# Memory keys and values as split products, and another order of the first stage and of the expert gather

## The chip, the cores and the metric

The kernel runs on one core of one Trainium2 chip. The metric is device time in microseconds (us) of one launch. Five engines work side by side, each through its own list of instructions in order: PE (TensorE, matrix products into the eight banks of PSUM), DVE (VectorE), ACT (ScalarE), POOL (GpSimd) and SP (SyncE, which here only issues transfers). They wait for one another by semaphores. Times inside an execution are counted from its first instruction.

## What is computed

A decoder layer on 256 tokens of width 1024, in float32. Cut to what matters:

```python
h = rms_norm(x); z = h @ W_in              # one projection, cut by columns
A = dilated_mixture_attention(zq, zk, zv)  # 3 groups of 4 heads
B = rwkv7_time_mix(zr)                     # recurrence over tokens, 8 heads
# C: attention of the tokens into 256 memory tokens
k, v = jnp.split(rms_norm(mem) @ w_mem_kv, 2, axis=-1)
k = rms_norm(k, k_gain); sc = q @ k.T * scale; C = softmax(sc) @ v
x = x + (sum of sigmoid(h W_g + b) * (branch @ W_b)) @ W_out
x = x + moe_ffn(rms_norm(x))               # 32 experts, 4 of them for each token
```

## The kernel before

Tokens lie in two tiles of 128 (`NT`), the width in eight chunks of 128 (`KC`). The first part of the launch, up to about 490 us, makes the three branches; then come the 32 experts, whose weights of 12 MB each stream from memory through eight slots of 2 MB and two more that are filled ahead.

**Order.** The list `ORDER` (line 91) names the stages of the first part. Every engine walks through it and does its own share of each stage. So a stage that stands earlier in the list stands earlier on all engines, and an engine that waits in a stage does nothing of the next.

- `rz` 0 to 3: the columns of branch B; `normm`: norm of the memory tokens; `lora`, `kk`, `bonus`, `tilde`, `tok`, `L`, `inv_a`, `inv_b`, `seq`, `gn`: branch B.
- `ck`, `cv`: memory keys and values; `cq`: memory queries; `ckq_T`: their transposes; `attn_s`, `attn_t` with 3: branch C.
- `aq`, `ak`, `av` with g: queries, keys and values of group g of branch A; `attn_s` (scores and softmax) and `attn_t` (transposed probabilities times values) with g: its attention. `gates`: sigmoid gates and merge.

**Split products.** A product with weights of `W_in` is made as three products of a faster number type (fp32r): operand = high part + low part, and hi·hi + hi·lo + lo·hi are summed in PSUM. The tokens' parts are `h_hi`, `h_lo`. The weights come in loads of 1 MB into three raw slots, and each load is two "quarters". For a quarter ACT copies the weights into `w_hi` (`high_parts`), DVE subtracts that from the weights into `w_lo` (`low_parts`), and PE multiplies (`channel_quarter`, 24 products of 256 columns, or `token_quarters`, four quarters of 12 products of 512 columns). There is room for four quarters, so ACT and DVE run at most four ahead of PE; each stage asks for its own four and the three behind them when ACT or DVE comes to it, and a stage without weights asks for three quarters ahead:

```python
n, q = quarters(st, arg), FIRST_QUARTER[(st, arg)]
if n:
    low_parts(q + (n if st in ("cq", "aq", "ak", "av") else 1) + QUARTERS - 1)
if st in stages:
    stages[st](arg)
if not n and st not in ("vec", "normx"):
    low_parts(q + QUARTERS - 1)
```

SP loads a raw slot again once the quarters in it are split. The memory's keys and values alone are plain float32 products (`memory_tiles`, line 547) with `memT`, straight from the raw slots.

**Banks.** `claim` hands out the eight banks in turn; a bank is claimed again only when its content of eight claims ago has been read out (`drained`).

**Experts.** `two_experts` (line 950) is PE's list for two experts j and j+1: first products, gathered tokens (`gather`, the token rows of the next two experts, into bank `XG`), second products into bank `YB`, and the weighted sum back (`scatter`). DVE's share is `expert` (line 1413), ACT's `two_experts` (line 1766).

Of the kernel before, what the change touches and what calls it, by code (L numbers as in the profile page):

```python
# [40 lines left out]
P = 128  # L41
# [43 lines left out]
for _n, _c in (("ident", 128), ("jblk", 128), ("amask", NG * 256), ("strict", CH), ("incl", CH), ("level", LEVELS * CH),  # L85
# [6 lines left out]
         ("kk", 0), ("ck", 0), ("bonus", 0), ("tilde", 0), ("cv", 0), ("tok", 0), ("cq", 0), ("ckq_T", 0), ("attn_s", 3), ("L", 0), ("attn_t", 3), ("gates", (2, 0)), ("inv_a", 0), ("gates", (2, 1)), ("inv_a", 1), ("gates", (2, 2)), ("inv_b", 1),  # L92
         ("gates", (2, 3)), ("inv_a", 2), ("aq", 0), ("inv_b", 2), ("ak", 0), ("inv_a", 3), ("av", 0), ("inv_b", 3),
         ("attn_s", 0), ("inv_a", 4), ("attn_t", 0), ("inv_b", 4), ("aq", 1), ("inv_a", 5), ("ak", 1), ("inv_b", 5),
         ("av", 1), ("seq", 0), ("attn_s", 1), ("seq", 1), ("attn_t", 1), ("seq", 2), ("aq", 2), ("seq", 3), ("ak", 2),
# [8 lines left out]
def quarters(stage, arg):  # L104

    return {"rz": 4 if arg != 3 else 2, "cq": 4, "aq": 4, "ak": 4, "av": 4, "gates": 2}.get(stage, 0)


def weight_loads():
# [5 lines left out]
    lasts = {"ck": 5, "cv": 5, "gates": 3.3, "L": 4.5, "tok": 3, "attn_s": 3, "attn_t": 3, "inv_a": 1, "inv_b": 2, "seq": 2}  # L115
    out, free, held, now, q, after = {}, [-9.0] * RAW, [-1] * RAW, 0.0, 0, -1
    for i, (st, a) in enumerate(ORDER):
# [24 lines left out]
PLAIN = ("mk", "mv", "wb")  # L142
# [17 lines left out]
def build(nc, A, out):  # L160
    ctx = ExitStack()
    with ctx:
# [27 lines left out]
        A1 = sb("A1", [P, 6, 1024])  # L190
        PY = sb("PY", [P, 4096])
# [252 lines left out]
        def _(pe):  # L444
# [62 lines left out]
            def token_quarters(kind, idx, q0, halfway=None):  # L507

                tiles = [claim(kind, *idx, t) for t in range(NT)]
                for q in range(q0, q0 + 4):  # L510
                    pe.wait_ge(S("w_lo_ready"), q + 1)
                    hi, lo = part_quarter(w_hi, q), part_quarter(w_lo, q)
                    for t, bank in enumerate(tiles):
                        for k in range(2):
                            kc, ts_ = 2 * (q - q0) + k, slice(t * P, (t + 1) * P)
                            mm(bank[:, :], h_hi[:, kc, ts_], hi[:, k, :], start=(kc == 0), stop=False)  # L516
                            mm(bank[:, :], h_hi[:, kc, ts_], lo[:, k, :], start=False, stop=False)  # L517
                            ins = mm(bank[:, :], h_lo[:, kc, ts_], hi[:, k, :], start=False, stop=(kc == KC - 1))  # L518
                        if q == q0 + 3:
                            done(ins, kind)  # L520
# [26 lines left out]
            def memory_tiles(kind, weight):  # L547

                tiles = [claim(kind, t) for t in range(NT)]
                for h in range(2):  # L550
                    w = raw(pe, (weight, 0, h))
                    for t, bank in enumerate(tiles):
                        for k in range(4):
                            kc = 4 * h + k
                            ins = mm(bank[:, :], memT[:, kc, t * P:(t + 1) * P], w[:, k * W:(k + 1) * W],  # L555
                                     start=(kc == 0), stop=(kc == KC - 1))
                        if h:
                            done(ins, kind)

# [390 lines left out]
            def two_experts(r, g, j):  # L950
# [8 lines left out]
                first_product(r, g, j + 1)  # L959
                pe.wait_ge(S("act_ready"), k + 1)  # L960
# [3 lines left out]
                gather(r, g, j + 1)  # L964
# [30 lines left out]
            pe.wait_ge(S("y_last"), 1)  # L995
# [6 lines left out]
        def _(dve):  # L1002
# [75 lines left out]
            def normx(_):  # L1078
# [290 lines left out]
            for i, (st, arg) in enumerate(ORDER):  # L1369
                stage_no[0] = i  # L1370
# [715 lines left out]
```

## Time and profile before

| | us |
|---|---|
| median of 3 runs | 1408.31 |
| the runs | 1407.87 to 1409.65 |
| the profiled execution, its own time | 1407.13 |
| its span, first to last instruction | 1405.3 |
| PE busy | 1311.4 |
| DVE busy | 490.0 |
| ACT busy | 294.5 |
| mean transfer rate over the span | 331 GB/s |

The profiled execution's own time is 1.8 us above its span and 1.2 us below the median of the runs. Busy is the sum over the whole span, with stages of very different limits in it.

### The profile page before, as it was taken

The numbers are of one execution on the slowest core, as the hardware profiler recorded it, in microseconds if no ns is written. First come the engines' busy times: TensorE is split into PE (matmuls) and PEld (weight loads), VectorE is DVE, ScalarE is ACT, GpSimd is POOL, SyncE is SP. The second block draws the span as 40 slices with busy tenths as digits, with TensorE's granted clock in tenths as the row PEclk, the third lists the DMA queues.
The fourth block names the chain that finished last, engine by engine and source line by source line (L and its number), as shares of the span: only waits on it lengthen the run. The fifth ranks groups of instructions, "written<-read, shape, count | busy, mean of one in ns | idle before, by whom it ended". The sixth has DMA issues, their size and how long they took to land.

```text
span 1405.3 us, 20336 instructions
## 1 busy us (share of the span) xinstructions
PE 1311.4 (93%) x8281; PEld 706.4 (50%) x8281; DVE 490.0 (35%) x898; ACT 294.5 (21%) x609; POOL 69.2 (5%) x114
## 2 busy tenths in 40 slices
PE   5998998989999999999999998999999999989997
PEld 5857887877898543433433333333333333333332
DVE  5565455454743332322322322223222232222322
ACT  5544335433631111111110100101000000000001
POOL 0011123211100000000000000000000000000000
PEclk9999999999999999999999999999999999999999
DMA  9333333313377999999999999999999999999996
GB/s 294 121 103 109 121 122 120 121 62 107 107 266 248 396 376 428 427 427 427 428 428 429 428 430 429 427 430 427 429 429 428 430 427 429 428 429 429 427 429 278
DMA packets 70084, 464.74 MB, mean 331 GB/s; under 512 B 6254, under 2 KB 26440, under 8 KB 45320
## 3 DMA queue, kind: packets, MB, share of 16 engines
q1 hardware_dynamic: 69508, 459.61, 80.1%
q10 hardware_dynamic: 516, 4.28, 0.8%
q8 instruction: 43, 0.70, 0.2%
q14 instruction: 17, 0.14, 0.0%
HBM read 462.83 MB, written 1.05 MB: 330 GB/s over the span
## 4 chain that ended last, share of the span: by engine, by line
PE 60%; DMA 35%; DVE 2%; ACT 1%; issue 1%; POOL 0%; SPq 0%; DVEq 0%; ACTq 0%; POOLq 0%
DMA ring<-in_exp_w 24%; PE bank L921 15%; DMA PY<-in_exp_w 10%; PE bank L944 8%; PE bank L603 4%; PE bank L791 3%; PE bank L893 3%; PE bank L881 3%; PE bank L501 3%; PE bank L502 3%; PE bank L503 3%; PE bank L516 2%; PE bank L518 2%; PE bank L517 2%; PE bank L801 2%; PE bank L555 2%
## 5 line engine op out<-in xcount | busy, mean ns | idle before, releaser
L921 PE MATMUL bank<-ring,merged 128*64 128x512 f32 x1504 | 334.5, 595 | 21.1 <-DMA ring<-in_exp_w 21.1
L921 PEld LDWEIGHTS bank<-ring,merged 128*64 128x64 f32 x1504 | 105.3, 137 | 244.6 <-issue 203.4
L1411 DVE TENSOR_TENSOR x<-x,bank 128x512 f32<-128x512 f32 x128 | 82.0, 682 | 355.6 <-PE bank L893 355.6
L1507 ACT ACTIVATE A<-bank 128x512 f32<-128x512 f32 x90 | 52.3, 598 | 467.0 <-PE bank L921 444.2
L1022 DVE TENSOR_TENSOR w_lo<-ring,w_hi 128x1024 fp32r<-128x1024 f32 x78 | 96.6, 1246 | 91.2 <-ACT w_hi L1507 91.2
L944 PE MATMUL bank<-ring,gains 128*64 128x512 f32 x480 | 109.4, 597 | 15.2 <-DMA ring<-in_exp_w 14.5
L1436 DVE TENSOR_TENSOR A<-bank,ajunk 128x512 f32<-128x512 f32 x48 | 32.9, 685 | 259.6 <-PE bank L900 259.6
L1507 ACT ACTIVATE w_hi<-ring 128x1024 fp32r<-128x1024 f32 x78 | 81.7, 1060 | 102.3 <-PE bank L518 65.1
L501 PE MATMUL bank<-h_hi,w_hi 128*128 128x256 f32 x304 | 90.0, 296 | 1.9 <-DVE h_lo L1092 1.9
L503 PE MATMUL bank<-h_hi,w_lo 128*128 128x256 f32 x304 | 86.0, 283 | 0.0
L502 PE MATMUL bank<-h_lo,w_hi 128*128 128x256 f32 x304 | 85.9, 283 | 0.0
L1507 ACT ACTIVATE const<-bank 128x512 f32<-128x512 f32 (+1 forms) x65 | 31.8, 489 | 238.9 <-PE bank L936 122.7
L944 PEld LDWEIGHTS bank<-ring,gains 128*64 128x64 f32 x480 | 33.2, 136 | 80.8 <-issue 64.4
L893 PE MATMUL bank<-const 64*128 64x512 f32 x256 | 72.3, 641 | 0.0
L881 PEld LDWEIGHTS bank<-const,xn 128*128 128x128 f32 x544 | 63.3, 192 | 13.8 <-issue 13.8
L881 PE MATMUL bank<-const,xn 128*128 128x128 f32 x544 | 67.8, 278 | 0.7 <-DVE const L1338 0.7
L944 PE MATMUL bank<-ring,A 128*64 128x512 f32 x288 | 67.8, 602 | 0.0
L921 PE MATMUL bank<-PY,merged 128*64 128x512 f32 x256 | 58.2, 596 | 7.5 <-DMA PY<-in_exp_w 7.5
L516 PE MATMUL bank<-w_hi,h_hi 128*128 128x512 f32 x160 | 64.5, 403 | 0.0
L921 PE MATMUL bank<-A,merged 128*64 128x512 f32 x256 | 58.0, 594 | 6.7 <-DMA A<-in_exp_w 6.7
L518 PE MATMUL bank<-w_hi,h_lo 128*128 128x512 f32 x160 | 62.6, 391 | 0.0
L517 PE MATMUL bank<-w_lo,h_hi 128*128 128x512 f32 x160 | 62.6, 391 | 0.0
(272 smaller groups left out, 1468.6 us busy)
## 6 DMA issues: line engine op xcount, KB each, us to landing
ring<-in_exp_w SPq DMA_DIRECT2D x142, 2048.0 KB, 33.1
PY<-in_exp_w SPq DMA_DIRECT2D x23, 2048.0 KB, 33.3
A<-in_exp_w SPq DMA_DIRECT2D x23, 2048.0 KB, 33.4
ring<-in_w_in SPq DMA_DIRECT2D x39, 1024.0 KB, 5.3
ring<-in_w_branch SPq DMA_DIRECT2D x6, 1024.0 KB, 5.2
ring<-in_w_mem_kv SPq DMA_DIRECT2D x4, 1024.0 KB, 5.1
EA<-in_exp_w ACTq DMA_DIRECT2D x2, 2048.0 KB, 10.6
EA<-in_exp_w SPq DMA_DIRECT2D x2, 2048.0 KB, 15.1
```

Source lines behind the costliest of these rows:

```text
L501: mm(bank[:, 0:T], hi[:, kc, :], h_hi[:, kc, :], start=(kc == 0), stop=False)
L502: mm(bank[:, 0:T], hi[:, kc, :], h_lo[:, kc, :], start=False, stop=False)
L503: ins = mm(bank[:, 0:T], lo[:, kc, :], h_hi[:, kc, :], start=False, stop=(kc == KC - 1))
L516: mm(bank[:, :], h_hi[:, kc, ts_], hi[:, k, :], start=(kc == 0), stop=False)
L517: mm(bank[:, :], h_hi[:, kc, ts_], lo[:, k, :], start=False, stop=False)
L518: ins = mm(bank[:, :], h_lo[:, kc, ts_], hi[:, k, :], start=False, stop=(kc == KC - 1))
L881: ins = mm(bank[:, kc % 4 * 2 * CAP:(kc % 4 + 1) * 2 * CAP], xn[:, t, kc * P:(kc + 1) * P], G[:, t, :], start=(t == 0), stop=(t == NT - 1))
L893: mm((C0, C1)[half][:, :], GTw[s, t * P:(t + 1) * P], ysb[s, :], start=True, stop=True).then_inc(S("c_filled"), 1)
L921: ins = mm(bank[hs, :], xgT[:, j // 2, kc, j % 2 * CAP:(j % 2 + 1) * CAP], w[:, row * 2 * D + c * W:row * 2 * D + (c + 1) * W], start=(kc ...
L944: ins = mm(YB[hs, :], actT[j % 2][:, (2 * c + s) * CAP:(2 * c + s + 1) * CAP], w[:, c * D + half * W:c * D + (half + 1) * W], start=(s + c ...
L1022: tt(part_quarter(w_lo, q), raw_quarter(dve, q), part_quarter(w_hi, q).bitcast(F32), ALU.subtract).then_inc(S("w_lo_ready"), 1)
L1507: return a.activation(o, i, ACT.Copy)
```

## The change

Memory keys and values become split products: `ck` and `cv` use `token_quarters` with `mem_hi` and `mem_lo`, new parts of the normed memory tokens, which ACT copies and DVE subtracts in `normm`; their eight quarters of weights are split by ACT and DVE like all others (86 quarters in all instead of 78), and the raw slots are free again after the split. `cq` stands before `tok`. `aq` 1 stands between `inv_a` 4 and `inv_b` 4, with `attn_t` 0 behind them. `aq` 2 stands before `seq` 1, and `ak` 2 before `seq` 3; DVE alone walks through another list, `VECTOR_ORDER`, in which the split of these weights comes first, then `seq`, then the norm of the heads. SP issues six small row transfers before its first weight load, not behind it. With the experts, PE gathers for the odd expert before its second products, and DVE reads that gather earlier. At the end PE waits for ACT's last copies themselves, not for an extra ACT instruction behind them.

```diff
-... ("tilde", 0), ("cv", 0), ("tok", 0), ("cq", 0), ("ckq_T", 0), ...
+... ("tilde", 0), ("cv", 0), ("cq", 0), ("tok", 0), ("ckq_T", 0), ...
-... ("attn_s", 0), ("inv_a", 4), ("attn_t", 0), ("inv_b", 4), ("aq", 1), ("inv_a", 5), ("ak", 1), ("inv_b", 5),
-... ("av", 1), ("seq", 0), ("attn_s", 1), ("seq", 1), ("attn_t", 1), ("seq", 2), ("aq", 2), ("seq", 3), ("ak", 2),
+... ("attn_s", 0), ("inv_a", 4), ("aq", 1), ("inv_b", 4), ("attn_t", 0), ("inv_a", 5), ("ak", 1), ("inv_b", 5),
+... ("av", 1), ("seq", 0), ("attn_s", 1), ("aq", 2), ("seq", 1), ("attn_t", 1), ("seq", 2), ("ak", 2), ("seq", 3),
+VECTOR_ORDER = list(ORDER)
+for _early, _late in ((("aq", 2), ("seq", 1)), (("ak", 2), ("seq", 3))):
+    _i = VECTOR_ORDER.index(_early)
+    VECTOR_ORDER[_i:_i + 2] = [("split", _early), _late, _early]
...
             def ck(_):
-                for t in range(NT):
-                    for half in range(2):
-                        drained(pe, "mT", t, half)
-                memory_tiles("ck", "mk")
+                pe.wait_ge(S("mem_lo_ready"), 2 * NT)
+                token_quarters("ck", (), FIRST_QUARTER[("ck", 0)], rows=(mem_hi, mem_lo))
 
             def cv(_):
-                memory_tiles("cv", "mv")
+                token_quarters("cv", (), FIRST_QUARTER[("cv", 0)], rows=(mem_hi, mem_lo))
...
                 first_product(r, g, j + 1)
+                gather(r, g, j + 1)
                 pe.wait_ge(S("act_ready"), k + 1)
                 second_product(gq, j, 0, range(4))
                 turn_both(k + 1)
                 second_product(gq, j, 1, range(4))
-                gather(r, g, j + 1)
                 pe.wait_ge(S("act_ready"), k + 2)
                 pe.wait_ge(S("y_evac"), k + 2)
...
-            pe.wait_ge(S("y_last"), 1)
+            pe.wait_ge(S("y_evac"), E + 1)
+            pe.wait_ge(S("gt_evac"), E + 1)
...
             def normm(_):          # DVE
                 scaled("mem", memx, memx, "memn_ready", 2)
                 turned("mT", "mem_norm", memT)
+                for t in range(NT):
+                    for half in range(2):
+                        cols = (slice(None), slice(4 * half, 4 * half + 4), slice(t * P, (t + 1) * P))
+                        dve.wait_ge(S("token_hi_ready"), 5 + 2 * t + half)
+                        tt(mem_lo[cols], memT[cols], mem_hi[cols].bitcast(F32), ALU.subtract).then_inc(S("mem_lo_ready"), 1)
...
+            def normm(_):          # ACT
+                for t in range(NT):
+                    for half in range(2):
+                        cols = (slice(None), slice(4 * half, 4 * half + 4), slice(t * P, (t + 1) * P))
+                        drained(act, "mT", t, half)
+                        copy(mem_hi[cols], memT[cols]).then_inc(S("token_hi_ready"), 1)
...
-                if n == 1:
+                if n == 0:
                     for row in list(ROWS)[1::2]:
                         sp.dma_start(row_tile(row), row_source(row)).then_inc(S("rows_landed"), 16)
```

What this makes of ACT's list between the last columns of branch B (`ring<-bank,omm`) and the first function of `lora` (a table load, then the tanh of `ring`), before:

```order
L1571 ACTIVATE ring<-bank,omm 128x256 x4
L1575 ACT_TABLE_LOAD
L1575 ACTIVATE ring<-ring 64x256
L1576 ACT_TABLE_LOAD
L1576 ACTIVATE ring<-ring 128x256
```

and of the change:

```order
L1513 ACTIVATE w_hi<-ring 128x1024
L1577 ACTIVATE ring<-bank,omm 128x256
L1513 ACTIVATE w_hi<-ring 128x1024
L1577 ACTIVATE ring<-bank,omm 128x256
L1513 ACTIVATE mem_hi<-merged 128x4x128 x4
L1588 ACT_TABLE_LOAD
L1588 ACTIVATE ring<-ring 64x256
```

Three of the keys' four quarters are now copied between the last columns, and the four copies into `mem_hi` stand ahead of `lora`.

DVE's list from the end of `kk` (`EA<-ring,vecT`) over `ck` (the norm of the heads, with `rst` and `gains`), `bonus` and `tilde` to the norm of `cq`, before:

```order
L1139 SCALAR_TENSOR_TENSOR EA<-ring,vecT 128x256 x4
L1163 SCALAR_TENSOR_TENSOR A<-bank,rst,gains 128x128 x8
L1146 TENSOR_TENSOR ring<-bank,ring 128x512 x2
...
L1155 TENSOR_TENSOR ring<-ring,EA 128x1024
L1022 TENSOR_TENSOR w_lo<-ring,w_hi 128x1024 x7
L1163 SCALAR_TENSOR_TENSOR A<-bank,rst,gains 128x128 x8
```

and of the change:

```order
L1138 SCALAR_TENSOR_TENSOR EA<-ring,vecT 128x256 x4
L1016 TENSOR_TENSOR w_lo<-ring,w_hi 128x1024 x4
L1162 SCALAR_TENSOR_TENSOR A<-bank,rst,gains 128x128 x8
L1145 TENSOR_TENSOR ring<-bank,ring 128x512 x2
...
L1154 TENSOR_TENSOR ring<-ring,EA 128x1024
L1016 TENSOR_TENSOR w_lo<-ring,w_hi 128x1024 x8
L1162 SCALAR_TENSOR_TENSOR A<-bank,rst,gains 128x128 x8
```

The keys' last quarter is split only after `kk` is done, and the values' last quarter only after `tilde`.

DVE's list in the last two steps of the recurrence (`seq` 2 and 3: two copies of a bank into `ring`, then the state) and the two head norms of group 2, before:

```order
L1273 COPY ring<-bank 128x256
L1275 COPY ring<-bank 128x256
...
L1022 TENSOR_TENSOR w_lo<-ring,w_hi 128x1024 x4
L1163 SCALAR_TENSOR_TENSOR A<-bank,rst,gains 128x128 x8
L1273 COPY ring<-bank 128x256
L1275 COPY ring<-bank 128x256
...
L1283 COPY ring<-bank 128x4x64
L1022 TENSOR_TENSOR w_lo<-ring,w_hi 128x1024 x4
L1163 SCALAR_TENSOR_TENSOR A<-bank,rst,gains 128x128 x8
```

and of the change:

```order
L1272 COPY ring<-bank 128x256
L1274 COPY ring<-bank 128x256
...
L1282 COPY ring<-bank 128x4x64
L1016 TENSOR_TENSOR w_lo<-ring,w_hi 128x1024 x4
L1272 COPY ring<-bank 128x256
L1274 COPY ring<-bank 128x256
L1279 TENSOR_TENSOR ring<-ring,bank 128x256
L1280 TENSOR_TENSOR ring<-ring,ePT 128x256
L1282 COPY ring<-bank 128x4x64
L1162 SCALAR_TENSOR_TENSOR A<-bank,rst,gains 128x128 x8
```

The head norm of `ak` 2 stands behind `seq` 3 on DVE, and that of `aq` 2 no longer between `seq` 2 and `seq` 3.

## Rows read from the trace of the kernel before

**Rows 1.** The page: busy tenths and GB/s in 40 slices of 35.1 us.

```profile
PE   5998998989999999999999998999999999989997
GB/s 294 121 103 109 121 122 120 121 62 107 107 266 248 396 376 428 427 427 427 428 428 429 428 430 429 427 430 427 429 429 428 430 427 429 428 429 429 427 429 278
```

**Rows 2.** SP's waits: us in total, times, longest; L1937 issues expert pieces.

```profile
SPq L1937 <- PE bank L921: 491.5, 122, 13.1
```

**Rows 3.** Timeline, start: start us, us, engine line, [idle before <- what ended it].

```profile
1.65 0.43 SPq L1978 DMA_DIRECT2D ring<-in_w_in  x1
...
4.49 0.38 SPq L1971 DMA_DIRECT2D A<-in_norm_ffn  x1
...
11.25 0.38 PE L464 MATMUL bank<-const,A 90*128 90x90 f32 x1 [11.25 <-DMA A<-in_norm_ffn]
```

**Rows 4.** Transfers issued in the first 24 us: size, us from issue to landing.

```profile
const<-in_consts ACTq DMA_DIRECT2D x1, 64.0 KB, 4.2
```

**Rows 5.** Timeline around the norm of the memory tokens and `lora`.

```profile
60.16 1.28 ACT L1575 ACT_TABLE_LOAD   x1
...
62.14 2.48 DVE L1074 TENSOR_TENSOR merged<-bank,vecT 128x512 f32<-128x512 f32 x4
...
63.70 2.59 PE L545 MATMUL bank<-ring,EA 64*128 64x256 f32 x12 [0.29 <-issue]
```

**Rows 6.** The page: the splits of a quarter (busy, mean ns, idle before).

```profile
L1022 DVE TENSOR_TENSOR w_lo<-ring,w_hi 128x1024 fp32r<-128x1024 f32 x78 | 96.6, 1246 | 91.2 <-ACT w_hi L1507 91.2
...
L1507 ACT ACTIVATE w_hi<-ring 128x1024 fp32r<-128x1024 f32 x78 | 81.7, 1060 | 102.3 <-PE bank L518 65.1
```

**Rows 7.** Chain that ended last: products of the memory keys, then `bonus`.

```profile
70.53 13.73 PE bank L555 x32
84.27 1.72 PE bank L596 x4
```

**Rows 8.** One stage of split products, `aq` 0, as a window (PE busy first, clock third from last).

```profile
190.84:201.90 11.06, 11.06 (x52) 8.93 (x48) 4.90 (x4) 5.87 (x13) 1.75 (x2) 1.00 0.89 314
```

**Rows 9.** Timeline of DVE: last instructions of `kk` and of `tilde`.

```profile
79.89 1.67 DVE L1139 SCALAR_TENSOR_TENSOR EA<-ring,vecT 128x256 f32<-128x256 f32 x4
...
93.81 1.22 DVE L1155 TENSOR_TENSOR ring<-ring,EA 128x1024 f32<-128x1024 f32 x1
```

**Rows 10.** Timeline: PE's waits in `attn_t` 0, `seq` 1, `seq` 3; one head norm on DVE.

```profile
245.66 1.97 PE L744 MATMUL bank<-const,PY 128*128 128x128 f32 x8 [3.25 <-ACT PY L1644]
...
306.03 0.90 PE L603 MATMUL bank<-ring,EA 64*64 64x64 f32 x20 [2.41 <-DVE ring L1273]
...
331.69 1.13 DVE L1163 SCALAR_TENSOR_TENSOR A<-bank,rst,gains 128x128 f32<-128x128 f32 x4 [1.62 <-POOL rst L1814]
...
334.65 1.33 PE L603 MATMUL bank<-ring,EA 64*64 64x64 f32 x20 [2.73 <-DVE ring L1273]
```

**Rows 11.** Windows: length, busy PE, PEld, DVE, ACT, POOL, PE's granted clock, DMA.

```profile
116.40:122.30 5.90, 2.37 (x17) 1.64 (x15) 2.93 (x9) 3.76 (x16) 2.40 (x4) 1.00 0.30 104
122.30:125.60 3.30, 3.23 (x8) 2.63 (x9) 0.69 (x1) 0.00 (x0) 0.00 (x0) 0.50 0.02 5
245.20:248.50 3.30, 2.84 (x14) 2.85 (x15) 0.00 (x0) 3.17 (x8) 0.00 (x0) 0.50 0.00 0
306.60:310.00 3.40, 3.40 (x68) 3.35 (x63) 1.07 (x3) 1.17 (x6) 0.00 (x0) 0.50 0.02 5
333.90:340.70 6.80, 6.05 (x84) 5.67 (x85) 3.33 (x8) 0.00 (x0) 1.92 (x6) 0.50 0.01 2
```

**Rows 12.** Timeline of the last expert and the end.

```profile
1382.52 3.65 PE L944 MATMUL bank<-ring,gains 128*64 128x512 f32 x16 [0.21 <-DMA ring<-in_exp_w]
...
1386.11 2.05 PE L881 MATMUL bank<-const,xn 128*128 128x128 f32 x16
...
1388.09 1.94 PE L944 MATMUL bank<-ring,A 128*64 128x512 f32 x8
...
1398.62 0.20 ACT L1507 ACTIVATE negh<-negh 128x1 f32<-128x1 f32 x1
```

More of the change, by code:

```diff
@@ L91 @@
 ORDER = [("vec", 0), ("normx", 0), ("rz", 0), ("angle", 0), ("rz", 1), ("rz", 2), ("rz", 3), ("normm", 0), ("kk_raw", 0), ("lora", 0),
-         ("kk", 0), ("ck", 0), ("bonus", 0), ("tilde", 0), ("cv", 0), ("tok", 0), ("cq", 0), ("ckq_T", 0), ("attn_s", 3), ("L", 0), ("attn_t", 3), ("gates", (2, 0)), ("inv_a", 0), ("gates", (2, 1)), ("inv_a", 1), ("gates", (2, 2)), ("inv_b", 1),
+         ("kk", 0), ("ck", 0), ("bonus", 0), ("tilde", 0), ("cv", 0), ("cq", 0), ("tok", 0), ("ckq_T", 0), ("attn_s", 3), ("L", 0), ("attn_t", 3), ("gates", (2, 0)), ("inv_a", 0), ("gates", (2, 1)), ("inv_a", 1), ("gates", (2, 2)), ("inv_b", 1),
          ("gates", (2, 3)), ("inv_a", 2), ("aq", 0), ("inv_b", 2), ("ak", 0), ("inv_a", 3), ("av", 0), ("inv_b", 3),
-         ("attn_s", 0), ("inv_a", 4), ("attn_t", 0), ("inv_b", 4), ("aq", 1), ("inv_a", 5), ("ak", 1), ("inv_b", 5),
-         ("av", 1), ("seq", 0), ("attn_s", 1), ("seq", 1), ("attn_t", 1), ("seq", 2), ("aq", 2), ("seq", 3), ("ak", 2),
+         ("attn_s", 0), ("inv_a", 4), ("aq", 1), ("inv_b", 4), ("attn_t", 0), ("inv_a", 5), ("ak", 1), ("inv_b", 5),
+         ("av", 1), ("seq", 0), ("attn_s", 1), ("aq", 2), ("seq", 1), ("attn_t", 1), ("seq", 2), ("ak", 2), ("seq", 3),
          ("gn", 0), ("gn2", 0), ("av", 2), ("attn_s", 2), ("gates", (1, 0)), ("gates", (1, 1)), ("gates", (1, 2)),
@@ L104, in quarters @@
 def quarters(stage, arg):
-    return {"rz": 4 if arg != 3 else 2, "cq": 4, "aq": 4, "ak": 4, "av": 4, "gates": 2}.get(stage, 0)
+    return {"rz": 4 if arg != 3 else 2, "ck": 4, "cv": 4, "cq": 4, "aq": 4, "ak": 4, "av": 4, "gates": 2}.get(stage, 0)
 def weight_loads():
-    lasts = {"ck": 5, "cv": 5, "gates": 3.3, "L": 4.5, "tok": 3, "attn_s": 3, "attn_t": 3, "inv_a": 1, "inv_b": 2, "seq": 2}
+    lasts = {"gates": 3.3, "L": 4.5, "tok": 3, "attn_s": 3, "attn_t": 3, "inv_a": 1, "inv_b": 2, "seq": 2}
     out, free, held, now, q, after = {}, [-9.0] * RAW, [-1] * RAW, 0.0, 0, -1
@@ L139, in weight_loads @@
     return out
-PLAIN = ("mk", "mv", "wb")
+PLAIN = ("wb",)
 RAW = 3
@@ L190, in build @@
         A1 = sb("A1", [P, 6, 1024])
+        with ExitStack() as until_experts:
+            mem_hi, mem_lo = part("mem_hi", [P, KC, T]), part("mem_lo", [P, KC, T])
         PY = sb("PY", [P, 4096])
@@ L545, in lora @@
                         done(mm(claim(kind, p)[:, 0:T], lhs, rhs, start=True, stop=True), kind)
[L547 to L558, printed above, removed]
             def heads_turn(kind, srckind, src):
@@ L1368, in _ @@
                       "seq": seq, "gn": gn, "gn2": gn2, "wo": wo}
-            for i, (st, arg) in enumerate(ORDER):
-                stage_no[0] = i
+            for st, arg in VECTOR_ORDER:
+                if st == "split":
+                    stage_no[0] = ORDER.index(arg)
+                    low_parts(FIRST_QUARTER[arg] + quarters(*arg) + QUARTERS - 1)
+                    continue
+                stage_no[0] = ORDER.index((st, arg))
                 n, q = quarters(st, arg), FIRST_QUARTER[(st, arg)]
                 if n:
-                    low_parts(q + (n if st in ("cq", "aq", "ak", "av") else 1) + QUARTERS - 1)
+                    low_parts(q + (n if st in ("ck", "cv", "cq", "aq", "ak", "av") else 1) + QUARTERS - 1)
                 if st in stages:
@@ L1452, in expert @@
                 tt(act_, lin_, sig, ALU.mult).then_inc(S("act_ready"), 1)
-                gathered(r, g, j)
                 if j % 2:
                     add_back(n, 0)
+                else:
+                    gathered(r, g, j)
                 add_back(n, 1)
@@ L1709, in gn2 @@
                     a.activation(s, s, ACT.Exp, scale=-0.5).then_inc(S("roots_ready"), 2)
-            stages = {"vec": vec, "normx": normx, "angle": angle, "rz": rz, "lora": lora, "kk": kkn, "ck": ck, "cv": cv, "cq": cq,
+            stages = {"vec": vec, "normx": normx, "normm": normm, "angle": angle, "rz": rz, "lora": lora, "kk": kkn, "ck": ck, "cv": cv, "cq": cq,
                       "ckq_T": ckq_T, "tilde": tilde, "attn_s": attn_s, "attn_t": attn_t, "outA": lambda _: outs(2), "gates": gates,
@@ L1795, in _ @@
                     serve(r)
-            copy(negh[:, 0:1], negh[:, 0:1]).then_inc(S("y_last"), 1)
         @block.gpsimd
```

21 lines of the change are left out of this document (12 added, 9 removed).

## The prediction, made before the changed kernel ran

> **What bounds the kernel now.** The page's slices come first [rows 1]: PE is busy at nine tenths nearly everywhere, and from slice 16 on, about 530 us, the transfers run at 427 to 430 GB/s to the end, a ceiling. So there are two regimes. Up to about 490 us PE's own list decides, with few gaps; behind that the stream of expert weights does, and a gap of PE there costs nothing. The two are tied: SP's waits show that expert pieces are issued when PE has used up a slot, 491.5 us of waiting on line 921 alone [rows 2]. The stream therefore starts at a time set by PE's first part and then lasts its bytes over a fixed rate. A microsecond won on PE ahead of 490 us should be won at the end; one won among the experts is lost, except in the tail behind the last bytes. I read the first part by PE's waits in the timeline, and then by windows for the clock.
>
> **The start.** PE's first instruction waits until 11.25 us for a row transfer issued at 4.49, which lies on SP's queue behind the first weight load of 1.65 [rows 3]; the norm of x and the first products hang on it. Now the last row is issued at about 4.1, only 0.43 us earlier, but with no megabyte ahead of it; the load itself leaves 2.8 us later, and ACT needs it for the first quarter. The one small transfer here with nothing ahead of it on its queue took 4.2 us [rows 4]: 4.1 + 4.2 would let PE begin at 8.3, a gain of 3.0. With the rows on ACT's own queue as late as before, or the weights late, it is 0. I take 1.8, a little over the middle.
>
> **Keys and values.** 32 instructions of float32 take 13.73 us for the keys [rows 7] and the same for the values. A stage of 48 split products took 11.06 us [rows 8], at 1.00 of the clock, as before. The gain is 2 x 2.67 = 5.3 us. But the operands must be made, and where they are made counts.
>
> ACT's four copies into `mem_hi` stand ahead of `lora`. DVE delivers the four tiles in 62.14 to 64.62 [rows 5]. A copy of 512 is not in the rows with this source; by the quarter's 1060 ns for 1024 [rows 6] it is between half of that and all; I take half, 0.55, as width halves. The last then ends at 65.2. From there ACT's two table loads, tanh and sigmoid lie ahead of PE's `lora` as before, when the first table load began at 60.16 and `lora` at 63.70, 3.54 us later [rows 5]. So `lora` starts at 68.75: **+5.05**. PE has nothing else to do there. DVE's four subtractions (half of 1246 ns each [rows 6], 2.5 us) lie within that wait.
>
> Three of the keys' quarters are split ahead; the fourth waits on DVE behind the whole of `kk`. Before, `kk` ended on DVE at 81.56 [rows 9], 11.0 us after PE's last product for it at 70.53 [rows 7]. PE does three quarters in 8.3 us (three fourths of 11.06); DVE needs 11.0 + 1.25 for the split: PE stands **3.95** us. The values repeat it: their fourth quarter waits for `tilde`, whose end was at 95.03 [rows 9], 10.76 us after the keys' products had ended at 84.27 [rows 7]; 10.76 + 1.25 against 1.72 for `bonus` and 8.3 for three quarters gives **2.0**. The splits of the other quarters (1.06 on ACT, 1.25 on DVE each) are hidden behind quarters of 2.77 on PE; without that cover each would cost the 2.3.
>
> `cq` ahead of `tok` lets DVE and POOL norm the queries while PE is busy with `tok`. Before, PE worked 2.37 of the 5.90 us from 116.40 [rows 11]; of these 3.5 idle us I leave the last 0.8 (ACT's last transpose copy), a gain of **2.7**.
>
> **The clock.** Behind the waits of the first part PE's granted clock falls to 0.50, the lower of its two levels (1.2 of 2.4 GHz): four stretches, 3.3 to 6.8 us long, each behind 2.4 to 3.5 us of idle PE [rows 10, 11]. Half of the busy time in them is lost: 1.6, 1.4, 1.7 and 3.0. The first goes with the wait ahead of it, **-1.6**. The new waits of 5.05 and 3.95 are longer than all of these, so I add 1.4 for each, the least of the four, **+2.8**; the 2.0 is shorter and I add none. The Trainium skill, "TensorE: Matmul & The Clock Gate", section "What's actually happening", says that the throttled clock is the default state and activity releases it, which speaks against a change that puts idle time into a dense stretch; the trace agrees, 0.50 behind each of the four. By that rule the third wait would cost its 1.4 too, and the sum would be 1.4 us less of a gain.
>
> First stage together: 5.05 + 3.95 + 2.0 + 2.8 - 5.3 - 2.7 - 1.6 = **+4.2**, a loss. With no low clock at the new waits it is +1.4; with stretches of 6.8 us (3.0 each, three of them) it is 10.4.
>
> **Group 0.** PE stood 3.25 us in `attn_t` 0 for the softmax [rows 10] and then lost 1.4 at the lower clock. With `aq` 1 (11 us of PE) between, the probabilities are long ready. `aq` 1's own fourth quarter is now split behind the softmax: ACT is done with that at about 245.6 and has two copies of 512 columns to make, as much as a quarter, then 1.06 and DVE's 1.25 [rows 6] make 249.0. PE would start on `aq` 1 near 242 (245.66 less the wait) and need it 8.3 later, at 250.3: just there. In `attn_t` 0 two banks come free only with DVE's head norm, for which I take off 0.3. Gain 3.25 + 1.4 - 0.3 = **4.4** (4.7 without the banks, 3.4 if the quarter is 1 us late).
>
> **Group 2.** `seq` 1 waited 2.41 us and `seq` 3 2.73 us for a copy on DVE [rows 10], which stood behind the softmax and behind a head norm; 1.7 and 3.0 went to the clock [rows 11]. `aq` 2 now hides the softmax, and `VECTOR_ORDER` puts the head norms behind `seq`. Together 9.85. What is late next: in `attn_t` 1 the third transpose and the first product claim the two banks of `aq` 2, which DVE reads out only after `seq` 1, at 1.13 us each [rows 10]: of these 2.26 PE can fill about 0.5 with the transposes ahead, so it waits 1.8. And `gn` now stands right behind `seq` 3, so it waits for DVE's last two copies of 256 columns; by the head norm of 512 they make about another 1.13. Gain 9.85 - 1.8 - 1.13 = **6.9**; if both new waits bring a low clock of 1.7 it is 3.5, and 8.7 if the banks are free.
>
> **The experts and the tail.** With the odd gather ahead of the second products, PE must wait for ACT to empty `YB`, which the gather used to cover; that lies behind the stream, so it costs nothing: if PE were the limit it would be 0.7 a pair. At the end it counts. The second-last piece was used at 1382.52, with the wait on the transfer just over [rows 12]; at 428 GB/s [rows 1] the next 2 MB come 4.9 us later, at 1387.4. PE started on it at 1388.09, behind the gather of 2.05 [rows 12]. Now it can start at 1387.5, when `YB` is empty: 0.6. The small ACT instruction of 0.20 at the very end [rows 12] goes too. Gain **0.8**, between 0.2 and 1.0.
>
> **The sum.** -1.8 + 4.2 - 4.4 - 6.9 - 0.8 = -9.7. The profiled execution took 1407.13 with a span of 1405.3; it lies 1.2 below the median of the runs, 1408.31. So the profile should show a span of 1395.6, and the median 1408.31 - 9.7 = **1398.6 us**.
>
> **Rivals.**
> - *The first stage gets off lightly*: no low clock and a late quarter that still fits. Then it is +1.4 or less, with the start at 3.0: 1394. For it: three of the four low stretches lasted no more than 3.4 us [rows 11], and part of one can lie in the wait itself. Against it: the order on ACT and DVE leaves the waits themselves no way out. Chance 0.16.
> - *The first stage loses what the reordering wins back in part*: low clock of 6.8 us behind all three waits, +10.4, and new waits in `attn_t` 1: 1404 to 1405. For it: one wait of 2.73 did have 6.8 us behind it. Chance 0.12.
> - *The gain does not reach the end*: the stream's start hangs on transfers and not on PE, so only the tail is won, 1407.5. Against it: SP waits for PE's slots throughout [rows 2]. Chance 0.06.
> - *Slower*: PE never regains its clock between `lora` and the end of the values because each wait comes before it has risen. Its work there (twice the 2.59 of [rows 5], then 1.7 + 11.1 + 1.7 + 11.1 [rows 7, 8], in all 30.8 us) at half speed would add 30.7 less the 6 us of waits that it then fills and the 2.8 already counted: 22, so 1398.6 + 22 = 1420. It decides from the point where about 13 us of that work run at the lower clock beyond what I counted. The Trainium skill's rule on the clock above allows it. Against it: in all four stretches dense work followed and the clock came back within 6.8 us [rows 11]. Chance 0.05.
> - My forecast has 0.61.
>
> **The numbers.** What a measurement of this kernel can tell from no change is about 0.2%, 2.8 us, so faster means below 1405.5. Faster: the forecast, the first rival and nine tenths of the second, 0.88; the same: the third and the rest of the second, 0.07; slower 0.05. The range takes in the first two rivals, 1392 to 1405: below 1392 lies what needs every bound at its best (-3.0 + 1.4 - 4.7 - 8.7 - 1.0 = -16, 1392.3), and above 1405 the last two with 0.11.
>
> **What the profile will show.** PE's first instruction at 8 to 10 us; a wait of PE for ACT of about 5 us ahead of `lora`; waits for `w_lo` of about 4 us in `ck` and 2 in `cv`; stages `ck` and `cv` otherwise at 11.1 us; no waits over 1 us at `attn_t` 0, `seq` 1, `seq` 3; short ones in `attn_t` 1 and at `gn`; the clock at 0.50 in the first stage and at no place between 240 and 340 us. PE should then reach the first expert 9 us earlier than before, and the stream run at 428 GB/s from there. The forecast is wrong if the waits in the first stage are missing or grow over 10 us, or if PE reaches the experts earlier and the end does not follow.

## The result and the profile after

The changed kernel takes **1405.99 us** in the median of 15 runs (1402.23 to 1406.86), beside 1408.5 of the kernel before in 15 runs on the same chip (1406.51 to 1410.37). The ratio is 0.9981, with a 95% interval of 0.9974 to 0.9989: 2.7 us faster, where 9.7 were forecast and the range ended at 1405. By the prediction's own bound (faster below 1405.5) this counts as "the same", to which it gave 0.07. The profiled execution took 1406.08 with a span of 1404.2. Two of the 15 runs, at a mean granted clock of 0.994 and 0.995, took 1402.23 and 1403.15; the other 13, at 0.991 to 0.993, took 1405.49 to 1406.86. Ratios below are against the kernel before, run beside each kernel; "span" is that of the one profiled execution.

**The start.** First rows of SP's queue and PE's first instruction in the timeline of the changed kernel, which answer to [rows 3]:

```profile
3.45 0.29 SPq L1983 DMA_DIRECT2D A<-in_norm_ffn  x1
3.79 3.12 SPq L1990 DMA_DIRECT2D ring<-in_w_in  x3
...
8.15 0.38 PE L469 MATMUL bank<-const,A 90*128 90x90 f32 x1 [8.15 <-DMA A<-in_norm_ffn]
```

The last row lands 4.7 us behind its issue, not 6.8: PE starts 3.1 us earlier.

**Up to `lora`.** The timeline that answers to [rows 5], here with ACT's copies into `mem_hi` ahead of the table load:

```profile
60.02 2.42 ACT L1513 ACTIVATE mem_hi<-merged 128x512 fp32r<-128x512 f32 x4 [2.72 <-DVE merged L1068]
...
62.46 1.28 ACT L1588 ACT_TABLE_LOAD   x1
...
66.00 0.80 PE L551 MATMUL bank<-ring,EA 64*128 64x256 f32 x2 [5.43 <-issue]
```

PE's waits in the fourth quarter of the keys and of the values, from its timeline:

```profile
89.44 0.79 PE L522 MATMUL bank<-w_hi,mem_hi 128*128 128x512 f32 x1 [3.86 <-DVE w_lo L1016]
...
105.87 0.54 PE L522 MATMUL bank<-w_hi,mem_hi 128*128 128x512 f32 x1 [1.82 <-DVE w_lo L1016]
```

Windows (busy PE, PEld, DVE, ACT, POOL, PE's granted clock, DMA) over the four stretches at the lower clock, and over the place of the wait that `cq` should cover; they answer to [rows 11]:

```profile
65.23:75.47 10.24, 9.47 (x25) 4.72 (x26) 0.79 (x1) 5.30 (x14) 1.68 (x2) 0.50 0.00 0
89.12:92.53 3.41, 3.09 (x7) 2.48 (x8) 3.41 (x4) 0.12 (x1) 0.00 (x0) 0.50 0.54 164
106.19:109.60 3.41, 3.41 (x9) 2.63 (x8) 3.03 (x3) 0.60 (x1) 0.00 (x0) 0.50 0.76 223
116.40:122.30 5.90, 5.90 (x55) 4.77 (x56) 2.45 (x2) 3.78 (x17) 0.92 (x2) 1.00 0.75 237
...
365.60:369.01 3.41, 3.41 (x12) 2.78 (x11) 2.69 (x7) 1.52 (x8) 0.00 (x0) 0.50 0.65 229
```

The first of them covers `lora` whole: from 66.00 to 75.08 it takes 9.1 us, before from 63.70 to 68.66, 5.0 us. The place of the wait for the queries' norm, idle for 3.5 us before, is full.

**Groups 0 and 2.** PE's waits on DVE from 314 to 346 us, in total, times, longest; they answer to [rows 10]:

```profile
PE bank L694 <- DVE ring L1282: 1.0, 1, 1.0
PE bank L594 <- DVE ring L1272: 1.0, 3, 0.7
PE bank L735 <- DVE A L1162: 0.9, 1, 0.9
PE bank L753 <- DVE A L1162: 0.4, 1, 0.4
```

Those of 3.25, 2.41 and 2.73 are gone. Behind them PE waits in `attn_s` 2, as before, but this time with a low clock (the last window above):

```profile
364.28 4.24 PE L723 MATMUL bank<-A 128*128 128x128 f32 x16 [1.95 <-ACT A L1513]
```

**The stream.** Page of the changed kernel, GB/s in 40 slices (compare [rows 1]), then SP's wait that answers to [rows 2], then the window 580 to 600 us of before and of the changed kernel:

```profile
GB/s 296 150 60 122 91 151 121 114 101 89 120 248 275 391 379 427 402 427 426 428 429 428 429 428 429 428 428 428 429 427 428 429 427 429 428 429 428 428 428 281
```

```profile
SPq L1949 <- PE bank L912: 494.6, 122, 13.2
```

```profile
580.00:600.00 20.00, 20.00 (x102) 7.91 (x100) 7.79 (x15) 2.21 (x4) 0.00 (x0) 1.00 1.01 429
```

```profile
580.00:600.00 20.00, 19.26 (x92) 6.46 (x90) 7.11 (x14) 2.21 (x4) 0.00 (x0) 1.00 0.97 381
```

The stream starves once, for (429 - 381) / 429 x 20 = 2.2 us of bytes. PE reaches the first expert product at 490.02 instead of 493.23, and the span ends only 1.1 earlier. In the tail PE now starts on the second-last MB as it lands. From an earlier piece, at which PE waits for the stream in both kernels, to the end of the span it takes 31.8 us, and before 32.6 (before, then the changed kernel):

```profile
1372.73 3.65 PE L921 MATMUL bank<-PY,merged 128*64 128x512 f32 x16 [0.34 <-DMA PY<-in_exp_w]
```

```profile
1372.38 3.65 PE L912 MATMUL bank<-PY,merged 128*64 128x512 f32 x16 [0.34 <-DMA PY<-in_exp_w]
...
1387.14 1.94 PE L935 MATMUL bank<-ring,A 128*64 128x512 f32 x8 [0.94 <-DMA ring<-in_exp_w]
```

**Where the time went, by PE's timeline of both kernels:** start -3.1; from there to the first products of `L` +9.1 (first `L` product 127.62 before, 133.65 now); group 0 -4.6; group 2 -6.1 up to `attn_s` 2, then +1.7 there and just behind it, net -4.4; together -3.0, and -3.2 at the first expert. Among the experts +2.9, tail -0.8.

### The profile page after: what moved, and what is told of

Its sections match the earlier page's. It is cut to its first block, busy times and chain, and to the rows that moved or that the text cites. A ratio compares the mean times of both kernels' runs of the same rounds, so it can differ in the third digit from the quotient of the medians.

```text
span 1404.2 us, 20439 instructions
## 1 busy us (share of the span) xinstructions
PE 1309.7 (93%) x8313; PEld 710.3 (51%) x8313; DVE 500.7 (36%) x910; ACT 305.1 (22%) x620; POOL 69.3 (5%) x114
## 4 chain that ended last, share of the span: by engine, by line
PE 59%; DMA 35%; DVE 3%; issue 2%; ACT 1%; SPq 0%; POOL 0%; DVEq 0%; ACTq 0%
PE bank L912 16%; DMA ring<-in_exp_w 15%; DMA PY<-in_exp_w 10%; DMA A<-in_exp_w 10%; PE bank L935 7%; PE bank L594 4%; PE bank L782 3%; PE bank L522 3%; PE bank L884 3%; PE bank L523 3%; PE bank L524 3%; PE bank L506 3%; PE bank L507 3%; PE bank L508 3%; PE bank L872 2%; PE bank L792 2%
## 5 line engine op out<-in xcount | busy, mean ns | idle before, releaser
L1016 DVE TENSOR_TENSOR w_lo<-ring,w_hi 128x1024 fp32r<-128x1024 f32 x86 | 105.2, 1239 | 83.3 <-ACT w_hi L1513 83.3
L1513 ACT ACTIVATE w_hi<-ring 128x1024 fp32r<-128x1024 f32 x86 | 89.5, 1058 | 82.1 <-PE bank L524 50.5
L1408 DVE TENSOR_TENSOR merged<-bank,ffn_gain 128x512 f32<-128x512 f32 x34 | 23.4, 688 | 212.8 <-PE bank L872 212.8
L1513 ACT ACTIVATE const<-bank 128x512 f32<-128x512 f32 (+1 forms) x65 | 31.8, 489 | 219.6 <-PE bank L927 106.0
L935 PEld LDWEIGHTS bank<-ring,gains 128*64 128x64 f32 x480 | 31.8, 136 | 55.7 <-issue 53.9
```

The source lines that it names most:

```text
L935: ins = mm(YB[hs, :], actT[j % 2][:, (2 * c + s) * CAP:(2 * c + s + 1) * CAP], w[:, c * D + half * W:c * D + (half + 1) * W], start=(s + c ...
L1016: tt(part_quarter(w_lo, q), raw_quarter(dve, q), part_quarter(w_hi, q).bitcast(F32), ALU.subtract).then_inc(S("w_lo_ready"), 1)
L1513: return a.activation(o, i, ACT.Copy)
```

## The experiments

Each kernel was timed in five rounds against the kernel before. My theory: (a) the order on ACT and DVE, not the split products, makes the first stage longer, and the wait ahead of `lora` costs its low clock too; (b) the odd gather ahead of the second products delays the slots' release and starves the stream. The rivals: the loss belongs to the split itself; an earlier PE gives nothing at the end.

**e1_gather_back**: the changed kernel, gather in its old place (on DVE `gathered` too).

```diff
                 first_product(r, g, j + 1)
-                gather(r, g, j + 1)
...
                 second_product(gq, j, 1, range(4))
+                gather(r, g, j + 1)
```

> The changed kernel with the odd expert's gather put back behind the second products, on PE and on DVE; all else stays. Theory A (the earlier gather delays the second products, so SP gets their slots back 2 us late once, and the stream starves there by 2 to 3 us): the transfers' slice between 560 and 600 us goes from 402 back to about 427 GB/s, PE still reaches its first expert product at 490.1, and the median falls from 1405.99 by 2.9 less the 0.6 that the gather had won in the tail, to about 1403.7. Rival B (the stream's own start does not follow PE, the dip has another cause): the dip stays and the median is 1406 to 1406.6.

Measured: 1403.3 us, 0.9959 [0.9945, 0.9972] against 0.9981 of the change: 3 us won. SP's issues of expert pieces, here and then in the changed kernel:

```profile
570.66 0.33 SPq L1946 DMA_DIRECT2D PY<-in_exp_w  x1
580.98 16.71 SPq L1946 DMA_DIRECT2D ring<-in_exp_w  x4
```

```profile
570.39 0.33 SPq L1949 DMA_DIRECT2D PY<-in_exp_w  x1
582.84 15.54 SPq L1949 DMA_DIRECT2D ring<-in_exp_w  x4
```

From one issue to the next 10.3 us, as before the change (572.64 to 582.96), with the gather ahead 12.45: later by 2.1, a gather. PE's chain of the changed kernel shows it ahead of the product that frees the slot, and a gap of 0.74 that it used to cover:

```profile
577.08 1.98 PE bank L872 x16
579.06 3.58 PE bank L935 x16
582.65 1.02 PE bank L891 x8
583.67 3.58 PE bank L935 x16
587.25 0.74 issue
```

The window from 580 to 600 us is at 423 GB/s. Theory A holds.

**e2_gather_only**: the kernel before with the same move alone.

```diff
                 first_product(r, g, j + 1)
+                gather(r, g, j + 1)
...
                 second_product(gq, j, 1, range(4))
-                gather(r, g, j + 1)
```

> The kernel before with the odd gather alone moved ahead of the second products, on PE and on DVE. Theory A: PE reaches the first expert at 493.3 as before, a slice near 560 to 600 us falls to about 400 GB/s, and the end comes 2.9 less 0.6 later, 1410.8 beside 1408.5. Rival B: no dip, and only the tail's 0.6 are won, 1407.9.

Measured: 1409.92 beside 1409.22, 1.0009 [1.0000, 1.0018], so no gain, and at the median less loss than expected (in the profiled execution it is there, see the table below). The window from 580 to 600 shows the dip in a kernel that differs in nothing else:

```profile
580.00:600.00 20.00, 19.26 (x97) 7.49 (x97) 7.80 (x15) 2.06 (x4) 0.00 (x0) 1.00 0.99 376
```

**e3_mem_plain**: the changed kernel with plain float32 products of keys and values.

```diff
-PLAIN = ("wb",)
+PLAIN = ("mk", "mv", "wb")
...
-                token_quarters("ck", (), FIRST_QUARTER[("ck", 0)], rows=(mem_hi, mem_lo))
+                memory_tiles("ck", "mk")
```

> The changed kernel with keys and values of the memory as plain float32 products again (their quarters, splits and copies gone); the new order, the rows at the start and the gather stay. Theory A (the first stage's loss of 9.1 us is the split's: 5.2 and 3.9 and 1.8 of waits, 4.1 and 1.4 and 1.6 of low clock, less 5.3): the waits ahead of lora and in the keys and values are gone, the first stage is 13.4 us shorter than in the changed kernel, PE reaches the first expert at 477, and the median is 1392.8. Rival B (the end does not follow an earlier PE, since the loss among the experts grows with the lead): PE at 477 but 1400 or more. Rival C (the first stage's low clock comes anyway, from the order): PE not earlier than 483, 1399.

Measured: 1400.85, 0.9939 [0.9925, 0.9952]; PE at the first expert at 486.67. Theory A missed by 8 us, and C came nearest. The timeline of PE shows new waits in `cq`, each with a stretch of low clock:

```profile
100.62 0.77 PE L522 MATMUL bank<-w_hi,h_hi 128*128 128x512 f32 x1 [2.98 <-DVE w_lo L1031]
...
110.22 0.78 PE L522 MATMUL bank<-w_hi,h_hi 128*128 128x512 f32 x1 [2.58 <-DVE w_lo L1031]
```

**e4_hi_late**: the changed kernel, ACT's copies behind `lora`'s tanh and sigmoid, DVE's subtractions behind `kk_raw`.

```diff
                 a.activation(wag[:, 1, :], wag[:, 1, :], ACT.Sigmoid).then_inc(S("wlo_ready"), 1)
+                mem_highs()
...
                         ins.then_inc(S("kk_raw"), 1)
+                mem_lows()
```

> The changed kernel with ACT's four copies into mem_hi behind the tanh and sigmoid of lora, and DVE's four subtractions behind kk_raw; the products stay split. Theory A (the copies ahead of the table load make the wait of 5.2 us ahead of lora, and that wait the low clock of 10.2 us): no wait over 1 us ahead of lora, no low clock over it, PE reaches the first expert 6 to 9 us earlier, near 483, and the median is about 1399. Rival B (the work is only moved: PE waits as long in kk or at the first quarter of the keys for the late mem_lo): the waits of the first stage sum to what they did, 1404 to 1406.

Measured: 1397.03, 0.9915 [0.9901, 0.9928]; 9 us for a place in ACT's list. `lora` follows the transposes at once, and PE reaches the first expert at 481.02, 9.0 earlier than in the changed kernel:

```profile
58.65 3.20 PE L482 MATMUL bank<-const,A 128*128 128x128 f32 x16 [1.81 <-DVE A L1059]
61.78 0.80 PE L551 MATMUL bank<-ring,EA 64*128 64x256 f32 x2
```

Theory A holds for the wait. The clock was at 0.50 only from 59.21 to 62.62, over the transposes (3.20 us for 1.97) and the first of `lora`. At `attn_s` 2 PE is 7.3 us earlier; the other 1.7 of the 9.0 are there because `attn_s` 2 kept its clock in this execution, and no run shows that the copies' place decides that.

**e5_plain_tok**: e3 with `tok` ahead of `cq` as before the change.

```diff
-         ... ("cv", 0), ("cq", 0), ("tok", 0), ...
+         ... ("cv", 0), ("tok", 0), ("cq", 0), ...
```

> The plain float32 products of the run before this one, now with tok ahead of cq again, so that of the change only the start, groups 0 and 2, the gather and the tail are left. Theory A (in the run with plain products the queries' weights came late because the plain weights hold their slots up to the end of the values: 2.98 and 2.58 us of waiting in cq, and two stretches of low clock; with tok ahead that is covered): no wait for w_lo in cq, attn_s 3 begins at about 119.5 in place of 126.2, the first expert product at about 480, the median falls from 1400.85 to 1394.5. Rival B (these waits are of the plain products and not of the order): the waits stay in cq, and the median is within 2 us of 1400.85.

Measured: 1397.22, 0.9912 [0.9897, 0.9927]. The waits in `cq` are gone, `attn_s` 3 begins at 120.9 and the first expert at 481.8; 3.6 of the 6.4 us that were expected came; the clock was at 0.50 for 6.8 us from 118.5, over `attn_s` 3. A holds in its place and not in size. This kernel is the change without the split and without the move of `cq`, and is 9.7 us faster than the change (0.9981 - 0.9912 = 0.0069): these two cost that, together with the low clock at `attn_s` 2, which this execution did not have.

**e6_fourth_early**: the changed kernel, the fourth quarters split at the end of `lora` and of `bonus`, on both engines.

```diff
-                    low_parts(q + QUARTERS - 1)
+                    low_parts(q + QUARTERS - (st not in ("lora", "bonus")))
```

> The changed kernel with the fourth quarter of the keys split ahead of kk, and the fourth of the values ahead of tilde, on ACT and on DVE; nothing else. Theory A (the two waits of 3.9 and 1.8 us and the low clock behind each are of this order alone): both waits are gone, the first expert product comes 7 to 8.6 us earlier than 490.1, and the median is about 1398. Rival B (the wait moves on: to cq, whose first quarters are still split behind tilde, or to bonus, which needs kk's end): the waits at w_lo or in bonus sum to over 3 us, 1402 to 1404. The wait of 5.2 us ahead of lora stays in both.

Measured: 1402.36, 0.9948 [0.9933, 0.9962]. The two waits went; 1.08 in `bonus` and 1.92 in `cq` came, nearly the 3 us that B named, and the clock was at 0.50 from 60.0 to 77.0 in this execution. PE reached the first expert at 485.73, 4.3 earlier, where A had 7 to 8.6. Rival B, whose range holds the median.

**e7_hi_late_back**: e4 and e1 together.

> The kernel with the late copies into mem_hi (1397.0) and the odd gather back behind the second products. Theory A (each costs by itself: the copies at lora, the gather in the stream): no slice under 415 GB/s behind 520 us, median 1394.3. Rival B (the stream's dip costs nothing when PE comes early, since SP is ahead by then): 1397 to 1398.

Measured: 1394.66, 0.9898 [0.9883, 0.9913]. No slice but the last is under 415 GB/s behind 520 us; 2.4 us won on e4. Theory A holds.

**e8_best**: e7, the fourth quarters early, and the queries' first splits ahead of `tilde` on DVE.

```diff
+VECTOR_ORDER.insert(VECTOR_ORDER.index(("tilde", 0)), ("split", ("cv", 0)))
```

> All repairs in one: the copies into mem_hi behind the tanh and sigmoid of lora, the fourth quarters early, the first three quarters of the queries ahead of tilde on DVE, and the odd gather back behind the second products; the products of keys and values stay split. Theory A (the split itself wins 5.3 us once it waits for nothing): no wait over 1 us and no low clock in keys, values and queries; the first expert product 9 us earlier than the 481.0 of the run with late copies, at about 472, median 1384 to 1386. Rival B (tilde, now later on DVE, makes tok wait, or the clock falls elsewhere): a wait in tok of 3 us or more, 1390 or more. Rival C (the stream has a limit of its own ahead of the first expert, which an earlier PE meets): PE waits for a transfer at the first experts, and the end gains less than 3 us on the late copies with the gather back.

Measured: **1388.12**, 0.9853 [0.9839, 0.9866], the fastest kernel here. PE's groups from 66.87 to 104.4 us show one wait, for `kk`'s end in `bonus`, and none in keys, values and queries (the clock is 1.00 up to 348 us):

```profile
L525 PE MATMUL bank<-w_hi,mem_lo 128*128 128x512 f32 x32 | 12.7, 396 | 0.0
...
L588 PE MATMUL bank<-EA,const 128*128 128x512 f32 x4 | 2.0, 618 | 1.8 <-DVE EA L1142 1.8
```

Taking these waits away wins 6.5 us on e7, where 9 were expected. What the split itself gives is in PE's timeline: from start to start the values take 93.50 - 81.86 = 11.64 us and the keys 11.8, in place of 13.73 each:

```profile
81.86 0.80 PE L523 MATMUL bank<-w_hi,mem_hi 128*128 128x512 f32 x1
...
93.50 0.39 PE L523 MATMUL bank<-w_hi,h_hi 128*128 128x512 f32 x1
```

**e9_warm_lora**: the changed kernel with idle PE filled by transposes of which nothing is used.

```diff
+                first = claim("lw", 0)
+                for _ in range(44):
+                    nc.tensor.transpose(first[:, 0:P], ident, ident)
                 pe.wait_ge(S("lora_landed"), 48)
```

> The changed kernel with 44 transposes of the identity (about 5.0 us of PE's time, into a bank that lora overwrites) ahead of PE's wait in lora; they compute nothing that is used. The wait's end does not move. Theory A (the low clock over lora comes from PE standing idle for 5.4 us): PE is idle there for less than 1 us, the granted clock is 1.00 over lora, lora lasts 5.0 in place of 9.1 us, the first expert product comes 4 us earlier than 490.1, and the median is about 1402. Rival B (the low clock comes from elsewhere, such as the waits of the second or two in normm ahead): the clock stays at 0.50 for 7 us or more, 1406.

Measured: 1400.88, 0.9944 [0.9931, 0.9956]: 5 us won by work that computes nothing. The window over `lora` in this kernel, and over `lora` in e6, which waited for 4.95 us:

```profile
66.71:71.70 4.99, 4.99 (x26) 2.62 (x26) 0.00 (x0) 3.82 (x11) 0.83 (x1) 1.00 0.00 0
```

```profile
67.44:76.30 8.86, 8.86 (x24) 4.21 (x25) 0.02 (x1) 4.36 (x11) 1.04 (x1) 0.50 0.00 0
```

Theory A holds: with PE's idle time filled, `lora` runs at 1.00 and takes 5.0 us in place of 9.1, though the wait ended no earlier (0.7 later). The clock had been at 0.50 from 58.97 to 62.38 and rose there, while only these transposes ran. The keys begin 3.6 us earlier than in the changed kernel; the first expert, at 484.77, comes 5.25 earlier, as `attn_s` 2 kept its clock here too, 1.7 us that are not `lora`'s.

**e10_best_tok**: e8 with `tok` ahead of `cq`.

> The kernel with all repairs (1388.1), with tok ahead of cq again as before the change. Theory A (cq ahead of tok wins the wait for the head norms of the queries and the low clock behind it, 2.7 and 1.6 us as forecast): a wait of 2 us for DVE's head norm is back ahead of attn_s 3, with a stretch at 0.50, and the median is 1392.4. Rival B (the repairs have made tilde late enough on DVE that tok ahead of cq waits for it as well): a wait in tok on top, 1395 or more. Rival C (the order of the two decides nothing here): within 1.5 us of 1388.1.

Measured: 1399.36, 0.9937 [0.9924, 0.9950], 11 us lost: rival B. PE waits in `tok` for `tilde`, which e8 put later on DVE:

```profile
100.97 3.25 PE L595 MATMUL bank<-const,ring 64*64 64x64 f32 x56 [5.46 <-DVE ring L1158]
...
121.98 0.66 PE L562 MATMUL bank<-const,A 128*128 128x128 f32 x4 [1.71 <-DVE A L1166]
```

**e11_start_only** and **e12_groups_only**: two parts of the change alone on the kernel before (for the groups: two lines of ORDER and `VECTOR_ORDER`).

```diff
-                if n == 1:
+                if n == 0:
                     for row in list(ROWS)[1::2]:
```

```diff
-         ("attn_s", 0), ("inv_a", 4), ("attn_t", 0), ("inv_b", 4), ("aq", 1), ...
-         ... ("seq", 1), ("attn_t", 1), ("seq", 2), ("aq", 2), ("seq", 3), ("ak", 2),
+         ("attn_s", 0), ("inv_a", 4), ("aq", 1), ("inv_b", 4), ("attn_t", 0), ...
+         ... ("aq", 2), ("seq", 1), ("attn_t", 1), ("seq", 2), ("ak", 2), ("seq", 3),
```

> The kernel before with the rows of SP's queue ahead of the first weight load, and nothing else. Theory A: PE's first instruction at 8.1 in place of 11.25, the whole first part 3.1 us earlier, the first expert product at 490.1, the median 3.1 lower, 1406 beside 1409. Rival B (the weights, now 2.8 us later, take it back by the second quarter): the first expert product at 493, no difference at the end.

> The kernel before with the new order of groups 0 and 2 alone (aq 1 ahead of attn_t 0, aq 2 ahead of seq 1, ak 2 ahead of seq 3, and DVE's own order). Theory A (each order wins what was seen in the changed kernel, 4.6 and 6.1 us, the second less 1.4 where attn_s 2 brings a low clock): the first expert product at 482.5 to 484, the median 9.3 to 10.7 under that of before, 1399. Rival B (part of the gain was the earlier start or the split's different timing): less than 6 us.

Measured: start 1405.68, 0.9979 [0.9968, 0.9990]; groups 1399.02, 0.9934 [0.9921, 0.9947], first expert at 483.34. Both A, though PE reached the first expert only at 491.55 in e11's profile, for two stretches of low clock that the kernel before did not have (3.4 us longer at `attn_s` 3, and 3.4 at `attn_s` 2). Start and groups make -0.0087 together, 12 us; e5, which has them with the gather and the tail, has -0.0088. The gather's cost does not show in this comparison; each of the three ratios is known to 0.0011 to 0.0015.

**What the gather costs, over all runs:** from PE's first expert product to the span's end.

| kernel | gather | us |
|---|---|---|
| before, e11, e12 | behind | 912.1, 912.2, 912.3 |
| e7, e8, e10 | behind | 911.9, 911.9, 912.0 |
| e1 (why it has 1.4 more stays open) | behind | 913.5 |
| change, e2, e3 | ahead | 914.2, 914.7, 914.6 |
| e4, e5, e6, e9 | ahead | 914.6, 914.6, 914.7, 914.1 |

About 2.5 us more, however early PE comes, and with the tail's gain already in it. By the medians of kernels that differ in nothing else it is 3 us (e1), 2.4 (e7) and 1.3 (e2). A microsecond that PE wins ahead of this reaches the end.

## Why the prediction was wrong

The forecast was a gain of 9.7, measured 2.7 at the median and 1.1 between the spans. Two steps failed, and a third was mis-sized.

- **The clock behind the first wait: failed.** "I add 1.4 for each, the least of the four" gave `lora` 1.4; it cost 4.1, 9.1 us in place of 5.0. The wait was longer than the four that I had read from the trace, and I priced it by the least loss that the shorter ones had shown. e9 takes the low clock away and leaves the wait: 3.6 us by the start of the keys; e4 takes both: 7.3 by `attn_s` 2. (At the end they have 5 and 9, with 1.7 from `attn_s` 2 in each.) That the values' wait of 1.8 brings none was wrong too: 106.19 to 109.60 at 0.50, about 1.7, half of its busy time. The rule of the Trainium skill, "TensorE: Matmul & The Clock Gate", section "What's actually happening", that activity releases a throttled default, had given it 1.4; the trace agrees there, and so does e9, where the clock rose to 1.00 while PE did unused work.
- **The gather at nothing: failed.** Of the wait that the gather used to cover I wrote "that lies behind the stream, so it costs nothing". The gather lies in the stretch where PE still sets when slots come free, so it held the next 1 MB back by 2.1 us: +2.9 in the stream (e1, e2, e7 and the table). The 0.7 a pair that I worked out for the case of PE as the limit is there as the gap of 0.74; I left out that at the first pairs PE is the limit.
- **The products: right in kind, mis-sized.** 11.06 was forecast a stage; without waits (e8) it was 11.6 and 11.8, a gain of 4.0 and not 5.3. The time of a stage was taken from `aq` 0, whose products follow each other faster (see the last section).
- **The waits of the first stage: right.** 5.05, 3.95 and 2.0 were forecast; 5.14 (5.43 less the 0.29 that was there), 3.86 and 1.82 measured, each with the cause named: ACT's copies ahead of the table load, DVE's `kk`, DVE's `tilde`.
- **`cq` ahead of `tok`:** right in kind, with no idle PE left from 116.40; no run measures its 4.3 alone, as in e10 other waits come with it. What I did not see is that the move hangs on the split: with plain products it brings 5.6 us of waits (e3 against e5).
- **The first stage as a sum:** forecast +4.2, measured +9.1. The measured waits (10.8) and low clock (4.1 + 1.5 + 1.7), the products as in e8 (-4.0) and `cq` as forecast (-4.3) make +9.8, so 0.7 is left unexplained.
- **The start:** 1.8 forecast, 3.1 measured. The better bound, 3.0, is near it by two errors that cancel: the last row was issued at 3.45, not 4.1, and took 4.7, not 4.2.
- **Group 0:** 4.4 forecast, 4.6 measured. **Group 2:** 6.9 forecast, 6.1 measured, with the waits in `attn_t` 1 at 1.3 for 1.8 and at `gn` at 1.0 for 1.13; a low clock in `attn_s` 2, which I had not expected, took back 1.7. Both alone (e12) give 0.66%, 9.3 us.
- **The tail:** 0.8, as forecast, and as it was split: with the gather behind again (e7) the last stretch takes 32.4 us, and before the change 32.6.

By its own criterion the forecast fell: PE reached the experts earlier, by 3.2 and not 9, and the end did not follow fully. The first stage came near the second rival ("loses what the reordering wins back in part"), which had +10.4 for it and a chance of 0.12: +9.1, by one stretch of 10.24 and two of 3.41 us where it had three of 6.8; but that rival ended at 1404 to 1405, as it left the gather at nothing too. The gain of the start and of the groups' order, about 12 us, was there; the split lost most of it by where its copies stood, and the gather some more. With both mended, and the fourth quarters and the queries' first ones split early, the same products are 21 us faster than before (e8, 1 - 0.9853).

## What to carry to other kernels

Ask of each new preparation step not only how long it takes but which instruction of the path stands behind it in its engine's list: four copies of 0.6 us cost 7.3 us of PE's first stage where they stood ahead of a table load, and made PE wait for nothing a few lines later. A wait put into a dense stretch of PE can cost the low clock behind it as well; bound that by the busy time behind the wait at half speed, not by the shortest loss seen. And where PE frees the buffers of a saturated stream, what is moved ahead of the freeing product delays the stream, unless the trace shows that it has slots to spare at that very place.

## What the runs showed of the hardware

- Behind the wait ahead of `lora` the clock was at 0.50 for 10.24 us in the changed kernel; in e1, behind a wait of 4.95, from 66.1 to 79.8; in e6, with the same wait, from 60.0 to 77.0, begun ahead of it. Before the change 3.25 us of waiting was followed by 3.3 [rows 10, 11]. What sets the length stays open.
- The same wait did not always bring it. That of 1.95 us in `attn_s` 2 was followed by low clock in six of the fourteen profiled executions (the change, e1, e2, e6, e8, e11) and not in the other eight, though it lasted as long (1.95 to 1.97). That of 1.81 us for DVE ahead of the memory's transposes was followed or overlapped by low clock in six as well (e1, e4, e6, e7, e9, e10), and not in the other eight. One profile cannot give such a loss a fixed price.
- Split products of the memory follow each other every 235 ns and those of the queries every 227, in the same shapes and at the same clock (e8). Why stays open.
- The same small row transfer took 6.8 us from issue to PE's start behind a 1 MB load on its queue, and 4.7 ahead of it.
